# Another order of the attention heads in each tile, and other leads of attention over the filling work

## The diff under test

```diff
-LEADS = (0.07, 0.06, 0.1, 0.11, 0.13, 0.12, 0.17, 0.04)
-HEADS = (3, 2, 1, 0)
+LEADS = (0.1, 0.15, 0.16, 0.19, 0.07, 0.09, 0.1, 0.14)
+HEADS = (0, 3, 2, 1)
```

## The computation

```python
h = concatenate([meta, x])
n = rms_norm(h, norm_mix);  proj = n @ w_in           # q, k, v of A; q, k, v of B; gates ga, gb
# branch A, 4 heads, all keys:  bias = -slope[h] * |qpos - kpos| (0 for meta keys)
attn = softmax(q1 k1^T * scale + bias) - lam * softmax(q2 k2^T * scale + bias)
y_a = rms_norm(attn @ v, subln_g) * (1 - lambda_init)
# branch B, 8 heads: keys within 128 positions, meta keys, and a sink in the denominator
h = h + (sigmoid(ga) * (y_a @ w_ba) + sigmoid(gb) * (y_b @ w_bb)) @ w_o
h = h + (silu(m @ w_gate) * (m @ w_up)) @ w_down      # m = rms_norm(h, norm_ffn)
out = rms_norm(h, norm_final)[:, 16:]
```

## Baseline

| | before |
|---|---|
| median of 3 executions | 2503.07 us |
| profiled execution | 2482.29 us, span of its slowest core 2480.8 us |
| TensorE matmul (PE) | 2355.4 us busy, 95% |
| ScalarE (ACT) | 1286.1 us, 52% |
| VectorE (DVE) | 1092.3 us, 44% |
| GpSimd (POOL) | 498.8 us, 20% |

### Its profile

One profiled execution on the slowest core, in us unless ns is written; L12 is line 12 of the kernel. 1 busy time (PEld: TensorE's weight loads), 2 busy tenths in 40 slices (PEclk: granted clock), 3 DMA queues, 4 the chain that ended last, 5 costly groups with the idle time before them and its releaser, 6 DMA issues.

```text
span 2480.8 us, 54719 instructions; the slowest of 8 cores (2462.4 to 2480.8 us)
## 1 busy us (share of the span) xinstructions
PE 2355.4 (95%) x16927; PEld 1222.5 (49%) x17232; DVE 1092.3 (44%) x2218; ACT 1286.1 (52%) x2233; POOL 498.8 (20%) x710
## 2 busy tenths in 40 slices
PE   6999988899999999999999999999999999999898
PEld 3555444444555545555555555455555554555443
DVE  3444111013444555455444645464546464546532
ACT  2333264455566566656665656566566654664111
POOL 2111101012121221122112312230213131202200
PEclk9999999999999999999999999999999999999999
DMA  9889479776668463346434734373446346433452
GB/s 206 156 187 181 119 187 174 159 170 211 213 139 180 145 239 128 112 151 230 137 108 147 247 111 137 135 250 109 135 141 236 116 145 218 146 111 131 156 184 103
DMA packets 153374, 402.52 MB, mean 162 GB/s; under 512 B 16288, under 2 KB 58528, under 8 KB 151056
## 3 DMA queue, kind: packets, MB, share of 16 engines
q1 hardware_dynamic: 107136, 308.49, 38.1%
q0 software_dynamic: 45968, 90.51, 17.9%
HBM read 362.20 MB, written 88.64 MB: 182 GB/s over the span
## 4 chain that ended last, share of the span: by engine, by line
PE 85%; DMA 8%; issue 3%; ACT 2%; DVE 2%; POOL 0%; SPq 0%; ACTq 0%; DVEq 0%; POOLq 0%
PE psf L1234 25%; PE psf L1131 13%; PE psf L1249 12%; PE psf L1092 7%; PE psf L1185 6%; PE psf L1213 4%; DMA g_scr<-gst 4%; PE psf L1197 3%; PE psf L1052 2%; PE psf L1025 2%; PE psf L1049 2%; PE psf L1037 2%; DMA sgG<-g_scr 2%; PE psf L1102 2%; DMA Wqb<-w_qb 1%
## 5 line engine op out<-in xcount | busy, mean ns | idle before, releaser
L1321 ACT ACTIVATE Pt<-psf,cst 128x512 bf16<-128x512 f32 x1160 | 725.6, 689 | 265.2 <-PE psf L1092 150.9
L1234 PE MATMUL psf<-mT,Wr 128*128 128x512 bf16 x2698 | 639.6, 379 | 13.9 <-issue 5.6
L1234 PEld LDWEIGHTS psf<-mT,Wr 128*128 128x128 bf16 x2816 | 254.3, 98 | 334.6 <-issue 74.1
L1131 PE MATMUL psf<-kvv,Pt 128*128 128x129 bf16 x5664 | 404.3, 221 | 12.9 <-ACT Pt L1321 7.5
L1131 PEld LDWEIGHTS psf<-kvv,Pt 128*128 128x128 bf16 x5664 | 355.0, 98 | 109.1 <-issue 40.4
L1324 ACT ACTIVATE Pt<-psf 128x512 bf16<-128x512 f32 x444 | 244.5, 600 | 219.9 <-PE psf L1131 81.2
L1249 PE MATMUL psf<-Wr,hidT 128*128 128x512 bf16 x1345 | 322.3, 379 | 8.0 <-issue 3.1
L1453 DVE SCALAR_TENSOR_TENSOR psf<-wtab,psf 128x512 f32<-128x512 f32 x256 | 164.0, 691 | 242.9 <-PE psf L1092 242.6
L1185 PE MATMUL psf<-Zt,Wg 128*128 128x512 bf16 x986 | 236.3, 386 | 19.1 <-ACT gst L1339 15.7
L1092 PE MATMUL psf<-qn,kvk 64*128 64x512 bf16 x708 | 218.2, 384 | 8.6 <-ACT Pt L1324 3.4
L1092 PE MATMUL psf<-qs,kvk 64*128 64x512 bf16 x708 | 218.2, 384 | 3.6 <-ACT Pt L1321 2.6
(11 more groups left out here) (127 smaller groups left out, 2250.5 us busy)
## 6 DMA issues: line engine op xcount, KB each, us to landing
Wr<-w_scr SPq DMA_DIRECT2D x316, 512.0 KB, 4.6
g_scr<-gst SPq DMA_DIRECT2D x128, 256.0 KB, 5.4
sgG<-g_scr SPq DMA_DIRECT2D x64, 512.0 KB, 10.0
w_scr<-w_units POOLq DMA_DIRECT2D x40, 512.0 KB, 17.6
kvv<-v_scr POOLq DMA_DIRECT2D x16, 1032.0 KB, 6.2
xt<-x SPq DMA_DIRECT2D x32, 512.0 KB, 8.9
kvk<-k_scr POOLq DMA_DIRECT2D x32, 512.0 KB, 6.2
h<-x SPq DMA_DIRECT2D x32, 512.0 KB, 6.2
```

The costliest lines, as they stand in the source:

```text
L1131: ins = pe.matmul(PS3[:, 4 + qb // 2, at:at + 129], lhsT=pt[:, qb * 128:(qb + 1) * 128], rhs=va, start=(x["first"] and qb in (0, 2)), stop ...
L1234: ins = pe.matmul(bank(rbank(name)), lhsT=w[:, c * 256 + f % 2 * 128:c * 256 + (f % 2 + 1) * 128], rhs=mT[:, c, :], start=(c == 0), stop=( ...
L1321: act.activation(out=Pt[u["e"] % 8][:, :], in_=bank(u["bank"]), func=AF.Exp, scale=0.125, bias=cst[:, col:col + 1]).then_inc(a_p, 1)
```

## Timing with the edit

New time over old: 1.0041, so close to no change.

| | before | changed |
|---|---|---|
| median of 20 executions | 2496.51 us | 2501.9 us |
| profiled execution, span of its slowest core | 2480.8 us | 2493.6 us |
| TensorE matmul busy on that core | 2355.4 us | 2381.1 us |
| ScalarE, VectorE, GpSimd busy | 1286.1, 1092.3, 498.8 us | 1287.4, 1095.1, 500.8 us |

The change made the kernel slightly slower: the ratio of the times is 1.0041, 95% interval 1.0028 to 1.0053. Executions in which one die ran slowed are left out of every ratio and every mean over executions here, but not out of the medians. On a chip where both kernels were timed again, the changed one took 2491.88 us beside 2483.64, ratio 1.0033 (1.0015 to 1.0051).

What follows compares the result with a forecast made beforehand. TensorE was taken to bound the kernel. Gains of 10 us (gate stage) and 3 us (last tile), less 3 us (tile changes), net 10 us; from a measured 2503 us, with 2482 profiled, it expected 2490 us, range 2468 to 2512.

Steps and rivals of the forecast that it cites:

- net gain of 10 us: Whole kernel: 10 us gained in the gate stage, plus 3 us in the last tile, less 3 us at tile changes.
- within 2%: Whole kernel: the case that the time changes by no more than 2% either way, given a chance of 0.93.
- gain of 10 us in the gate stage: Attention against gate projections, 296 to 620 us: reordering wins a third of about 30 us of TensorE waits, 10 us.
- 3 us given back at the tile changes: Tile changes: branch B's blocks now meet the smallest head and then at once the widest, costing 3 us.
- TensorE sets the end, and under 100 us can be won: Whole kernel: TensorE is busy 2355.4 of 2480.8 us, so any other order can win well under 100 us.
- 3 us in the last tile: Last tile: its larger lead gains 3 us more.
- The strongest way to the other side: Seven tile changes: the head succession empties the exponentials' buffers, some 4 us each, giving 2520 us; no separate chance given.

## Looking back

### Why the prediction was wrong

The main cause of the measured outcome is that the new order puts large loads (K of heads 3 and 2, V of head 2) at each tile's start, beside the reads of the gates from HBM. VectorE's waits for gates went from 9.9 to 19.2 us a core; TensorE then waited for VectorE, and on the core of each pair that ends later (the slower core) TensorE's clock fell to half behind such waits, as behind one of 2.97 us. With only those three loads cut to an eighth, from tile 2 on, the changed kernel went from a median of 2491.88 to 2482.7 us (a mean of 2491.0 to 2482.3), level with the kernel before it (2483.64, ratio 0.9994, 0.9973 to 1.0015); with as many bytes cut from the other loads of these heads its median was 2490.79 us and its mean 2488.3. The whole change cost a ratio of 1.0041 (1.0028 to 1.0053); what it gains elsewhere, 4 us in the last tile, is less than this cost on the core that ends last.

- The forecast was 2490 us, 13 below the 2503 known then, from a net gain of 10 us. The measured 2501.9 us, beside 2496.51 for the kernel before, lies inside its range of 2468 to 2512 and on its side of "within 2%", but the direction is wrong: 0.41% slower, not faster. The sum itself gives 2493, as 2503 less 10; no term stands for the other 3 us. Two of its three terms failed, the gain of 10 us in the gate stage and the 3 us given back at the tile changes. That the total still came so near is luck in part: the new order alone costs 77 us and the new leads give 66 of them back, and the forecast names neither.
- "TensorE sets the end, and under 100 us can be won" was right. It was also one-sided. A reordering finds almost nothing to gain in a stage that is 97% busy, but it can lose much there. With the new order of the heads and the old leads the kernel took 2560.44 us beside 2482.94, with the new leads and the old order 2532.03.
- The leads were taken for a small term, 3 us in the last tile and part of the gate stage's gain. What they carry was missed altogether: with the heads already in the new order, the new leads are the difference between a ratio of 1.0307 and one of 1.0041, and 0.0266 of 2483 us is 66 us. The two halves of the change had to be read as one. That the leads belong to an order because they say how much fill is left to cover the waits of its heads is the likely reason; it was not tested.
- A gain of 10 us in the gate stage (where attention of tile 0 runs against the gate projections), because the longest run of exponentials starts later: this step failed, and it is the larger miss. From the first gate eviction to the last, the mean of eight cores was 340.6 us before and 340.2 changed. The faster cores of the pairs gained 5 us (339.1 to 333.8) and the slower ones lost 4.6 (342.0 to 346.6), of which part is chance: in four more profiles of kernels that are the same up to tile 2 the slower cores took 341.0 to 345.6 us, and the mean of the eight 336.1 to 339.8. The mechanism was half right, by one profile of each half. With the new order of the heads alone the stage took 334.6 us, 6 less than before; with the new leads alone it took 347.7, 7 more. So the new leads, which were counted in with the gain, took it back. The waits of TensorE for gate banks on the slowest core were 20.4 us, with one of 9.2, against 15.7.
- 3 us in the last tile, for its larger lead: right in size, not in its reason. Tile 7's gates came 201.4 us after tile 6's, where it had been 205.4; from there to the end both kernels need 180.5 us. But with the new leads alone the same stretch took 209.4 us, and with the new order alone 215.1: only the two together shorten it.
- 3 us given back at the tile changes: this step failed too. It was put down to the exponentials' buffers, with branch B next to the smallest head and the widest. What came instead was a collision of transfers, which the rows used did not show: from the last gate eviction to the first gate used in tile 6 the slower cores took 1459.0 us and not 1449.8, 9.2 us more, while the faster ones kept their 1444.9. Up to 6 of the 9.2 us are the clock: stretches at half of it cost the slower cores 7.7 us of full speed there and 1.7 before.
- The strongest way to the other side named 4 us at each of seven tile changes, by the exponentials' buffers, and 2520 us. Place and sign were right, mechanism and size were not: 9.2 us in all, and through DMA.

The Trainium skill, in "HBM Reference", section "Specifications (TRN2)", says that the two cores of a pair share the bandwidth of one HBM domain and that each gets about 358 GB/s when both stream. The profile agrees for the mean of a pair and not for each core: where the gates of tile 3 are used, core 0 of the changed kernel moved 382 GB/s and core 1 moved 317, 350 on average, with the same loads issued. That both streamed at the same moment, the traces do not show; their windows lie 18 us apart in each core's own time. The slower core's gate reads took a median of 17.6 us to land, the faster one's 14.6.

So one core of a pair loses twice: it moves fewer bytes in the same time where the loads collide, and behind its longer waits the clock falls. With the start's loads cut, the half-clock stretches of the slower cores shrank from 5.5 us of full speed to 1.7. What stays open is why one core moves less (which core it is changes from execution to execution), and why the spread in the gate stage persists (the smaller loads began at tile 2 and did not touch it). With the start's loads cut the slower core of a pair took 2474.9 us on average and the faster 2456.6, still further apart than the 2476.3 and 2463.7 of the kernel before. Nor was it tried which of the eight leads carries the 66 us.

### What to carry to other kernels

When a loop order changes, list every prefetch that hangs on "the one before is finished" and write down when it will now be issued and what travels at that moment; here a short iteration placed first put the loads of the two after it at the start, beside other reads. Parameters that were tuned for one order (leads, lags, shares) are part of that order: changing one without the other cost 3.1% and 2.0% here, both together 0.4%. And where the slowest core counts, compare the cores of a pair with one another, since a mean over cores hides what one of the two pays: here 9.2 us in the tiles for the slower core and nothing for the faster.

### What was not expected of the hardware

- Two cores of a pair that run the same program end 12.6 us apart on average in the kernel before (2476.3 and 2463.7) and 24.1 us apart in the changed one (2484.1 and 2460.0). With the three loads at a tile's start made small the gap was 18.3 us. Where these loads collide with the gate reads, the slower core moved 317 GB/s and the faster 382; the faster core ended 3.7 us earlier than before.
- 1.9 MB in 26 us in place of 0.5 MB in 22 us on GpSimd's queue (tile 3; such loads stand at every tile's start) was enough for 9 us over the whole kernel, although the DMA engines are only about half busy on average over the tiles (0.50 and 0.51 in 900 to 1180 us).
- Waits of TensorE that are short one by one lower its mean clock; behind one of 2.97 us it ran at half, eight matmuls in 3.18 us in place of 1.96. The mean was 0.9948 with 25.6 us of waits between 640 and 2200 us, and 0.9870 with 54.1 and with 70.8 us.
